# Four recurrent stages of a hybrid decoder step: waits, transposes, masks and low-rank products put in another order

## The diff under test

Four edits, none of which changes what is computed or how much of it.

1. *Turned tiles leave PSUM singly.* PE starts the transposes into banks 0 and 1 after `factors` alone; it waits for the halves to be out (`half_out`) only ahead of the third group, into bank 2, and for `bonus` only ahead of the first products into banks 6 and 7. The small transposes into bank 3 follow all the large ones. Each group has its own count of `tm`, and ACT copies each group when it is there. `pairs(0)` waits for two of the four copies, the first fill of the inverse for all four. POOL's wait for `tm` counts the four.
2. *Masks ahead of the inverse's sums.* DVE's list has `masked(c + 1)` ahead of `inverse_add(hh, c)`, for c = 0 to 2.
3. *Decode waits at its banks.* PE's waits ahead of the sample tokens' pairs are now for `state` and `y_chunk` alone. `kk_rt` (ACT's square root, which reads banks 0 and 1) is waited for ahead of the first product into bank 0; `t0s_in` (a DMA) and `zaa` (POOL) ahead of the products that read them.
4. *Low-rank products side by side.* `early(j, 0)` does columns 0 to 271 of both products, rows 0 to 63 into bank 0 and rows 64 to 127 into bank 1; `early(j, 1)` does columns 272 to 543. ACT does two Tanh of 272 columns after each, one for `lw` and one for `a_`.

```diff
                 if j < 3:
-                    pool.wait_ge(s["tm"], j + 1)
+                    pool.wait_ge(s["tm"], 4 * (j + 1))
...
-                if n == 0:
-                    wide(0, lora[0:64, cols], t12[0:64]).then_inc(s["lora_up"], 1)
-                elif n == 1:
-                    pe.wait_ge(s["tanhs"], 2 * j + 1)
-                    wide(0, lora[64:128, cols], t12[64:128]).then_inc(s["lora_up"], 1)
+                if n < 2:
+                    if n:
+                        pe.wait_ge(s["tanhs"], 2 * j + 1)
+                    for b, rows_ in enumerate((slice(0, 64), slice(64, 128))):
+                        mm = pe.matmul(ps[:, b, 0:HALF], lora[rows_, cols], t12[rows_, n * HALF:(n + 1) * HALF],
+                                       start=True, stop=True)
+                    mm.then_inc(s["lora_up"], 1)
...
                 pe.wait_ge(s["factors"], j + 1)
-                pe.wait_ge(s["bonus"], j + 1)
-                fill_close("tm", j)
+                fill("close", "tm", j)
                 for n, src in enumerate((v__, bt, kt_)):
+                    if n == 2:
+                        pe.wait_ge(s["half_out"], filled[0] + 1)
                     for c in range(4):
-                        pe.transpose(ps[:, n, P * c:P * (c + 1)], src[:, P * c:P * (c + 1)], ident)
+                        mm = pe.transpose(ps[:, n, P * c:P * (c + 1)], src[:, P * c:P * (c + 1)], ident)
+                    mm.then_inc(s["tm"], 1)
+                for n, src in enumerate((v__, bt, kt_)):
                     mm = pe.transpose(ps[0:NS, 3, P * n:P * (n + 1)], src[:, SEQ:TOK], ident)
                 mm.then_inc(s["tm"], 1)
...
-                        pe.wait_ge(s["tm_out"], 4 * (j + 1))
+                        pe.wait_ge(s["tm_out"], 4 * j + 2)
...
                 pairs(0)
+                pe.wait_ge(s["bonus"], j + 1)
...
                     mm.then_inc(s["sq"], 1)
+                pe.wait_ge(s["tm_out"], 4 * (j + 1))
                 fill("inv", j, 0)
...
                 pe.wait_ge(s["y_chunk"], 4 * (j + 1))
-                if j < 3:
-                    pe.wait_ge(s["kk_rt"], j + 2)
-                pe.wait_ge(s["t0s_in"], 16 * (j + 1))
-                pe.wait_ge(s["zaa"], j + 1)
...
+                if j < 3:
+                    pe.wait_ge(s["kk_rt"], j + 2)
                 for hh, n, hp, d in heads:
                     pe.matmul(ps[0:NS, hh, 0:64], d["m4"][0:NS, 2], tms[0:NS, 0, hp], start=True, stop=False)
+                pe.wait_ge(s["t0s_in"], 16 * (j + 1))
+                pe.wait_ge(s["zaa"], j + 1)
...
-                    act.wait_ge(s["lora_up"], 2 * j + 1)
-                    act.activation(h2(lw), pair(0), ACT.Tanh, bias=hw0[:, j:j + 1], scale=0.5).then_inc(s["tanhs"], 1)
-                elif n == 1:
-                    act.wait_ge(s["lora_up"], 2 * j + 2)
-                    act.activation(h2(a_), pair(0), ACT.Tanh, bias=ha0[:, j:j + 1], scale=0.5).then_inc(s["tanhs"], 1)
+                    act.wait_ge(s["lora_up"], 2 * j + n + 1)
+                    half = slice(n * HALF, (n + 1) * HALF)
+                    act.activation(lw[:, half], ps[:, 0, 0:HALF], ACT.Tanh, bias=hw0[:, j:j + 1], scale=0.5)
+                    act.activation(a_[:, half], ps[:, 1, 0:HALF], ACT.Tanh, bias=ha0[:, j:j + 1],
+                                   scale=0.5).then_inc(s["tanhs"], 1)
...
-                act.wait_ge(s["tm"], j + 1)
                 for n in range(3):
+                    act.wait_ge(s["tm"], 4 * j + n + 1)
                     act.activation(tm[:, n], cut(ps[:, n], 0, 4, P), ACT.Copy).then_inc(s["tm_out"], 1)
+                act.wait_ge(s["tm"], 4 * (j + 1))
                 act.activation(tms[0:NS], cut(ps[0:NS, 3], 0, 3, P), ACT.Copy).then_inc(s["tm_out"], 1)
...
                 masked(0)
+                masked(1)
                 for hh in range(2):
                     inverse_add(hh, 0)
-                masked(1)
+                masked(2)
                 for hh in range(2):
                     inverse_add(hh, 1)
-                masked(2)
+                masked(3)
                 for hh in range(2):
                     inverse_add(hh, 2)
                     turned(hh, 2)
-                masked(3)
```

More of the change, by code:

```diff
@@ L1777, in early @@
             def early(j, n):
-                if n == 0:
-                    if j:
+                if n < 2:
+                    if j and n == 0:
                         act.wait_ge(s["factors"], j)
-                    act.wait_ge(s["lora_up"], 2 * j + 1)
-                    act.activation(h2(lw), pair(0), ACT.Tanh, bias=hw0[:, j:j + 1], scale=0.5).then_inc(s["tanhs"], 1)
-                elif n == 1:
-                    act.wait_ge(s["lora_up"], 2 * j + 2)
-                    act.activation(h2(a_), pair(0), ACT.Tanh, bias=ha0[:, j:j + 1], scale=0.5).then_inc(s["tanhs"], 1)
+                    act.wait_ge(s["lora_up"], 2 * j + n + 1)
[3 more added lines that the diff above has]
+                                   scale=0.5).then_inc(s["tanhs"], 1)
                 elif n == 2:
```

## What the kernel has to compute

```python
def rwkv7_time_mix(p_b, shift_prev, wkv_prev, ...):
    ps = p_b + (prev - p_b) * mu
    r, k, v, wl, al, gl = split_last(ps, RWKV_SIZES)
    w_log = -softplus(-(w0 + tanh(wl) @ w_up)) - 0.5        # low-rank product 1
    decay = exp(-exp(w_log))
    a = sigmoid(a0 + al @ a_up)                             # low-rank product 2
    g = sigmoid(gl) @ g_up
    kk = k * k_k / norm;  k = k * (1 + (a - 1) * k_a)
    def step(S, inp):                                       # per token and head, state 64 x 64
        sa = einsum('bhvk,bhk->bhv', S, -kk_t)
        S = S * w_t + sa (kk_t * a_t)^T + v_t k_t^T
        return S, einsum('bhvk,bhk->bhv', S, r_t)
    y -> group norm, plus bonus (r . k . r_k) v, times g
```

## The kernel as it stood

| | before |
|---|---|
| median of three runs, us | 1271.76 (1271.44 to 1275.68) |
| the profiled execution, us | 1273.48 |
| its span, first to last instruction, us | 1271.7 |
| PE busy | 1208.5 us, 95% of the span |
| DVE busy | 706.7 us, 56% |
| ACT busy | 407.8 us, 32% |
| POOL busy | 87.8 us, 7% |
| the chain that ended last | PE 82%, DVE 13%, ACT 2% |

### One profiled run, no edit

The page is one execution under the profiler, slowest core; times in us unless marked ns, Lnnn a source line. Parts: engine busy times, 40 slices in busy tenths (PEclk is TensorE's granted clock), DMA queues, the critical chain, the costliest instruction groups (busy, mean ns, idle before and its releaser), DMA issues.

```text
span 1271.7 us, 25154 instructions
## 1 busy us (share of the span) xinstructions
PE 1208.5 (95%) x10591; PEld 1078.6 (85%) x10594; DVE 706.7 (56%) x1126; ACT 407.8 (32%) x792; POOL 87.8 (7%) x148
## 2 busy tenths in 40 slices
PE   7999999899999999999999999999999999999994
PEld 5658777577777788888798889999999999999994
DVE  6889999432442743753663386655444345344445
ACT  2110355343224333442452342242332132133120
POOL 1100000011130520020010020000000000000000
PEclk9999999999999999999999999999999999999997
DMA  9121644244100220230141145621223212212201
GB/s 339 43 106 66 206 123 150 88 165 152 61 11 26 89 98 19 75 122 19 62 148 61 46 139 175 252 100 67 95 72 102 98 67 100 100 67 100 100 34 71
DMA packets 39506, 127.64 MB, mean 100 GB/s; under 512 B 5234, under 2 KB 17522, under 8 KB 30178
## 3 DMA queue, kind: packets, MB, share of 16 engines
q1 hardware_dynamic: 36674, 120.95, 27.1%
q0 software_dynamic: 1440, 4.56, 1.1%
q10 hardware_dynamic: 1280, 0.53, 0.2%
HBM read 111.88 MB, written 14.13 MB: 99 GB/s over the span
## 4 chain that ended last, share of the span: by engine, by line
PE 82%; DVE 13%; ACT 2%; issue 1%; DMA 1%; DVEq 0%; SPq 0%; ACTq 0%
PE ps L949 13%; PE ps L948 13%; PE ps L952 13%; PE ps L976 6%; PE ps L929 5%; PE ps L985 5%; PE ps L1340 4%; DVE R L2055 4%; PE ps L987 4%; PE ps L986 4%; DVE small L2054 3%; PE ps L1291 2%; DVE small L2120 1%; PE ps L971 1%; DVE R L2271 1%
## 5 line engine op out<-in xcount | busy, mean ns | idle before, releaser
L560 ACT ACTIVATE wh<-land 128x1024 fp32r<-128x1024 f32 (+1 forms) x120 | 116.2, 970 | 184.7 <-PE ps L952 184.7
L570 DVE TENSOR_TENSOR wl<-land,wh 128x1024 fp32r<-128x1024 f32 (+1 forms) x120 | 135.2, 1127 | 26.7 <-ACT wh L560 25.9
L976 PE MATMUL ps<-xn,ring 128*128 128x272 f32 x576 | 148.4, 400 | 0.0
L948 PE MATMUL ps<-xhi,wh 128*128 128x272 f32 x512 | 138.3, 288 | 2.3 <-DVE wl L570 1.2
L949 PE MATMUL ps<-hl,wh 128*128 128x272 f32 x512 | 138.2, 289 | 0.0
L949 PE MATMUL ps<-xlo,wh 128*128 128x272 f32 x512 | 138.1, 289 | 0.0
L948 PE MATMUL ps<-hh,wh 128*128 128x272 f32 x512 | 138.1, 288 | 0.0
L976 PEld LDWEIGHTS ps<-xn,ring 128*128 128x128 f32 x576 | 104.1, 190 | 24.3 <-issue 6.2
L985 PE MATMUL ps<-xhi,wh 128*128 128x272 f32 x384 | 121.3, 316 | 1.3 <-ACT pb L1652 1.3
L987 PE MATMUL ps<-xhi,wl 128*128 128x272 f32 x384 | 110.8, 288 | 0.0
L986 PE MATMUL ps<-xlo,wh 128*128 128x272 f32 x384 | 110.6, 288 | 0.0
(11 more groups left out here) (417 smaller groups left out, 2341.8 us busy)
## 6 DMA issues: line engine op xcount, KB each, us to landing
land<-in_slabs SPq DMA_DIRECT2D x48, 1024.0 KB, 4.8
ring<-in_slabs SPq DMA_DIRECT2D x17, 1024.0 KB, 6.8
gates<-R SPq DMA_DIRECT2D x24, 272.0 KB, 2.4
merge<-gates SPq DMA_DIRECT2D x24, 272.0 KB, 4.2
land<-in_slabs SPq DMA_DIRECT2D x12, 512.0 KB, 3.9
xT<-in_mks SPq DMA_DIRECT2D x8, 512.0 KB, 5.5
R<-in_kv SPq DMA_DIRECT2D x24, 128.0 KB, 2.0
pb<-in_kv SPq DMA_DIRECT2D x24, 128.0 KB, 2.0
```

What stands on the lines that cost most here:

```text
L560: act.activation(hi, src, ACT.Copy).then_inc(s["weights_hi"], 1)
L570: eng.tensor_tensor(lo, src, hi.bitcast(F32), ALU.subtract).then_inc(s["weights_lo"], 1)
L948: pe.matmul(ps[:, b + h, 0:HALF], whi[:, k], hi[k][:, c], start=a, stop=False)
L976: mm = pe.matmul(ps[:, b, 0:HALF], W[:, k, c0_:c0_ + w], xn3[:, k, cols], start=a, stop=z)
```

## Forecast, written ahead of the run

PE, busy 95% of the span, was taken as the bound. Terms 5.1 + 2.35 + 5.4 + 3.0 + 2.4 = 18.25 us, from the median 1271.76 to 1253.5 us; range 1249.5 to 1261.5.

## On the chip

New time over old: 0.9852, so faster.

| | before | after |
|---|---|---|
| median of four runs, us | 1272.79 | 1255.88 (1255.03 to 1257.03) |
| the profiled execution, us | 1273.48 | 1255.15 |
| its span, us | 1271.7 | 1253.4 |
| PE busy | 1208.5, 95% | 1201.1, 96% |

The ratio of the two is 0.9852, with a 95% interval of 0.9816 to 0.9887: 1.5% faster, 16.9 us by the medians, where 18.25 were forecast.

A forecast was written before the change was run, and what follows sets the result against it.

The forecast's parts named there:

- Turned tiles and pairs(0): Stages 1 to 3: pairs(0) starts 1.7 us earlier each, 5.1; stage 0: 0.65 without the bonus wait, 0.95 at pairs(0).
- Stage 0's low-rank products: Chain ahead of stage 0's turned tiles: two products earlier by 0.5 us each, less 0.25 for Tanh: 0.75.
- Masks: Ahead of pairs(2) and pairs(3): eight waits behind DVE's masks go, 5.4 us.
- the cost that was put at 0: Third sums of the inverse, late behind masked(3) by at most 0.57 us in each of four stages; taken as 0.
- Low-rank products in the chunks: Six groups of four instructions in the chunks, two running at a time: 0.5 us each, 3.0 us.
- the lower end that was given: Gain of 0.45 us per low-rank group if the start costs as much as before; upper end 0.55.
- Decode: Sample tokens' pairs start earlier: 1.0 us kept in stages 1 and 2, 0.4 in stage 0; 2.4, between 0 and 3.9.
- wait that was foreseen behind DVE's small masks: At the sample tokens' small inverse, stages 1 and 2: PE waits about 0.5 to 0.8 us for DVE.
- More than forecast: Turned tiles: each change of output width empties the array, 0.16 us each; 2.6 us on top, 1250.9; 2 in 100.
- The sum: All terms over the four stages and the chunks: 18.25 us less, 1253.5 us.
- a fixed list: PE's work around the waits: a removed wait shortens the span by what PE starts earlier, unless another engine is later.
- slower by clock: Turned tiles to third sums: denser PE work lowers the granted clock, 16 us more, 1288; 3 in 100.

The follow-up runs named there:

- (c): Kernel before the change with only the low-rank products in halves and their Tanh edited; median 1270.36 us, ratio 0.9958.
- (a): Kernel before the change with only the turned tiles' new order, split copies and later bonus wait; median 1269.23 us, ratio 0.9958.
- (b): Kernel before the change with only DVE's masks moved one place earlier, ahead of the inverse's sums; median 1269.79 us, ratio 0.9963.
- (d): Kernel before the change with only the waits ahead of the sample tokens moved behind their pairs and small inverse; median 1269.98 us, ratio 0.9973.

## Looking back

### Why the prediction was right where it was, and what it missed

The time, 1255.88, is 2.4 us from the 1253.5 forecast and inside the range. By steps:

- **Turned tiles and pairs(0), 5.1 us and, of stage 0, 0.65 + 0.95.** Run alone 6.76 and 6.75 instead of 6.7. In the changed kernel each of stages 1 to 3 gains 0.74 at the turned tiles and 1.0 at pairs(0), 1.74 where 1.7 was said.
- **Stage 0's low-rank products, 0.75.** In (c) the turned tiles of stage 0 start 0.74 earlier by them, and in the changed kernel 1.42 (2.30 less the 0.88 of the beginning), for 1.4.
- **Masks, 5.4.** 5.34 and 5.27 alone. A wait that goes gives 0.70 in stages 1 to 3 and 0.55 in stage 0, for the 0.72 taken from stage 1. No sum is listed among PE's waits; the cost that was put at 0 was 0, with 0.1 us to spare.
- **Low-rank products in the chunks, 3.0.** 3.51 - 0.74 = 2.77: 0.46 each instead of 0.5. Four of them hold PE for 0.66 where they held it for 322.95 - 321.84 = 1.11; two do run at a time, and the start costs as much as before, the lower end that was given.
- **Decode, 2.4.** 2.38 alone. The wait that was foreseen behind DVE's small masks is there in stages 1 and 2, listed with 0.27 in each where 0.5 to 0.8 was named; moving DVE's two operations gave back 0.61 in each. The engine and the place were right, the size too high.
- **More than forecast**: if each change of the output's width had emptied the array, (a) would have gained 9.3. It gained 6.76, and the turned tiles with the hand-over take 451.91 - 450.19 = 1.72 with one change, hardly less than before with five (1.79); four times 0.16 would have made 0.64. The Trainium skill (TensorEngine Tiling (Array Packing), Key Properties) says that changing the tiling mode drains the engine; no run here shows a drain at these changes.
- **The sum.** The four parts, cleared of falls and stops, give 17.99 for 18.25. The changed kernel without the stop gives 17.99 too: the parts neither help nor hinder each other. That the two profiled executions differ by 18.3, nearly the forecast, is luck: 0.88 of it lies ahead of all that the change touches.

**What failed** is a step that wasn't there: I took PE's work between the waits as "a fixed list", which a wait removed only shifts. In stage 3 it isn't: PE, denser now, uses its instructions up while a transfer of the heads keeps the next packet back, and stands for 0.93 us; the stage gains 0.25 between pairs(0) and the chunks instead of 1.39. That is 1.14 of the 1.4 us between the forecast and the stretch; the rest is nearly all the low-rank term, 0.23 too large. Before, no stop followed the heads, so nothing in that trace's waits said so. The packet beside them could have: it begins at 668.80 and the 55th product starts at 671.14, 2.34 us behind it, as after the stops, so there was nothing to spare. In that kernel PE reaches the product 7.9 us after the heads are issued. Without the stop the changed kernel would reach it after 6.2, an estimate from the 6.65 that lie between pairs(0) and the product with the heads later: pairs(0) started 1.24 us behind the issue before, and starts 0.49 ahead of it now.

The rival *slower by clock* had the sign wrong: the clock's falls seen in the stages came behind the wait of 1.6 us at the sample tokens, in kernels that still had it: four falls behind twelve such waits, in six profiles. The eight profiles of kernels without this wait show none in the stages. The prediction's reading of the earlier trace rows was too broad, as a 9 there is any share from 90%: in that trace the clock was at half from 249 to 255.8 us and again behind the stages, but full in all four stages.

### What to carry to other kernels

Where PE's list is fixed and no other engine is late, waits can be priced one by one from the timeline and added; check for each the first engine behind it and how many tenths it has to spare. Moving a wait shows the next one: ask what the releasing engine still does ahead of the work that is now on the path, and move that too. An idle time of "issue" in the middle of a list without waits is a question to the DMA queues: look whether an instruction packet began shortly ahead of the point where the engine goes on (2.2 to 2.5 us here), and shift the large transfer beside it.

### What the runs showed of the hardware

- **Instructions compete with data.** In all seven profiles of kernels with the turned tiles' new order and the heads at their old place, PE stands for 0.8 to 1.4 us in stage 3, at the same product, and goes on 2.2 to 2.5 us after a 16 KB instruction packet begins. In the small products it takes an instruction every 16 ns (64 times a load and a product in 2.08 us), so it is there that a late packet is felt. The kernel before and (b), (c) and (d) have the same transfer and no stop; they reach that product 7.9 us after the heads' issue, 1.7 later than the changed kernel would without its stop, and 2.2 to 2.3 us behind their packet. So they seem to have nothing to spare.
- **A wait of 1.6 us may cost 3.** Behind it the granted clock fell in some executions and not in others of the same program, and a fall cost 1.4 to 1.5 us more.
- **A fall may cost nothing.** Behind the stages PE waits 2.33 us for DVE's split of weights (L570), in all kernels. In some executions the clock falls behind it; in the others PE is back at full clock and waits for DVE once more, 1.43 us at 736.87 in the changed kernel's timeline above. Before, the mean clock from 747 to 751 was 0.57 and the second wait isn't there; yet the changed kernel's lead, 17.74 us at the end of the stages, is 17.73 behind the second wait. There DVE sets the pace, and PE's clock makes no difference.
